# Hybrid RWKV-7 / MoBA / MoE layer on one core: modulation columns moved to the merge, z tiles ordered by head group with the preparation between them, attention projection in three passes of parts

## The chip, the cores and the metric

One core of a Trainium2 chip runs the whole layer in one program. The metric is the device time of one execution in microseconds (us), lower is better.

## The reference, cut to what matters

512 tokens, D = 1024, float32 throughout. The change touches the first third (projection and RWKV preparation) and the merge.

```python
mod = silu(c) @ w_ada + b_ada                 # 6 x 1024 columns: shift1 scale1 gate1 shift2 scale2 gate2
h = rms_norm(x, ln1_g) * (1 + scale1) + shift1
z = h @ w_in                                  # 1792 RWKV columns, 1536 attention columns, 2048 gate columns
y_a = rwkv7_time_mix(z_rwkv)                  # token shift; decay, rate and gate LoRAs; recurrence over 64-wide heads
y_b = moba_attention(z_att)                   # q, k, v for 8 heads of 64
merged = sigmoid(z_g[:, :D]) * (y_a @ w_br_rwkv) + sigmoid(z_g[:, D:]) * (y_b @ w_br_moba)
x = x + gate1 * (merged @ w_out)
h2 = rms_norm(x, ln2_g) * (1 + scale2) + shift2
x = x + gate2 * hierarchical_moe(h2)          # 32 experts, top 2 of a group
```

Only shift1 and scale1 (columns n = 0 to 3 of twelve blocks of 512) are needed before z. gate1, shift2, scale2 and gate2 (n = 4 to 11) are first used after the merge.

## The kernel before

Each engine has an instruction list written out by hand; they meet only through counted semaphores, so on each engine the order of the code is the order of execution. SyncE (SP) issues the large loads in one fixed order (`items`), each waiting until the buffer's last reader has finished.

**Start.** x is squared, scaled and transposed into `hT` (features on partitions). The modulation columns are multiplied on VectorE (`ada_step`, L891 to L896: block k of w_ada times c[k], added up), and summed over partitions by TensorE (`ada`, L1402/L1403 for n < 4; for n >= 4 one full matmul by ones, L1409, after GpSimd has added two halves, L773; VectorE then copies the sum, L910).

**z tiles.** `Z_TILES` = 12, 13, then 0 to 11: two LoRA input tiles, four r, four k and four v tiles. Every float32 operand is split into a high part (ScalarE copy to float32r, L511) and a low part (VectorE subtraction, L932), and a product is three float32r matmuls, high x high, high x low, low x high (`three_passes`, L1427): 24 matmuls of 128x512 a tile. Weights are split for 512 columns at a time (`cut_z_item`). ScalarE takes a tile out of PSUM scaled (L543), VectorE adds the shifted tokens (L958). Between the tiles VectorE runs the modulation columns n = 4 to 9.

**Attention projection and preparation.** VectorE puts `hT` together again from its parts (L969), then 12 `att_tile`s of 128 tokens x 512 columns run as plain float32 matmuls (L1468, 8 each, which the trace shows as 16 instructions), and between them the RWKV preparation for each of the four head pairs `ct`: two LoRA matmuls (`lora`, L1475), decay scan (L978), squares and bonus (L1494, L1501), reciprocal (L991), eight products, and the transposes of four operands for four token tiles (L1511), copied out by VectorE and ScalarE in turn. The scratch `xs` of the preparation is the memory of `x`, which the high part of h (`x_r`) overlays; so h must be whole before preparation begins.

**Then** `decay_end2` and `DECAYS` (L1017, L1021) and the masking of the solve (L1037) start the recurrence; it is followed by the group norm, attention, and the **merge**: for j = 0 to 15 a `project` (12 matmuls) and a `gate` (24 matmuls), ScalarE's sigmoid, VectorE's product (L1156, L1158) and the splitting of the next weights (`cut_item`, `cut_branch_weights`). TensorE does project 0, 1, gate 0, 1, then project and gate in turn. A bank of project j is reused by j + 2, which waits for VectorE's `mg_v`. After that the output projection, the routing and 32 experts, whose weights stream in.

Of the kernel before, what the change touches and what calls it, by code (L numbers as in the profile page):

```python
# [16 lines left out]
P = 128  # L17
SEQ, D = 512, 1024
# [66 lines left out]
def hybrid_layer(nc, A, out):  # L85
# [5 lines left out]
    with ctx:  # L91
# [3 lines left out]
        def pool_of(stack):  # L95
# [5 lines left out]
        mod = keep("mod", [P, 8, 512])  # L101

        NRING = 3
        parts_stack = ExitStack()
        sbr = pool_of(parts_stack)
        x_r, ring_r, hT_r, zr_r = (sbr(n, shape, f32r) for n, shape in (
            ("x_r", [P, KT, 512]), ("ring_r", [P, NRING, KT, 512]), ("hT_r", [P, KT, SEQ]), ("zr_r", [P, 14, SEQ])))
        mid_r = sbr("mid_r", [P, 2 * CT * SEQ + TT * 3 * W], f32r)
        tokm_r = sbr("tokm_r", [P, TT, CT, 4, P], f32r)
        parts_stack.close()  # L110
        x = keep("x", [P, TT, D])
# [31 lines left out]
        ADA_ORDER = [0, 2, 1, 3, 4, 5, 6, 7, 8, 9, 10, 11]  # L143
        ada_turn = ADA_ORDER.index

        def ada_acc(n):
            at = ada_turn(n)
            tiles_of = ((2, 2), (2, 3)) if at % 2 == 0 else ((3, 2), (3, 1)) if at < 11 else ((3, 2), (1, 3))
# [43 lines left out]
        zeros = sb("zeros", [P, 256])  # L192
        first.close()
# [54 lines left out]
        s_bias2, ada_sum = sem("s_bias2"), sem("ada_sum")  # L248
        ring_in = [sem(f"ring_in{i}") for i in range(NRING + 3)]
# [35 lines left out]
        lora_mm, lora_act, sq_act, ss_mm, ss_act = sem("lora_mm"), sem("lora_act"), sem("sq_act"), sem("ss_mm"), sem("ss_act")  # L285
        scan_done, exp_act, eprev_in = sem("scan_done"), sem("exp_act"), sem("eprev_in")
        bonus_in, bonus_mm, forms_done = sem("bonus_in"), sem("bonus_mm"), sem("forms_done")
        turn_mm, turn_v, turn_a, prep_done = sem("turn_mm"), sem("turn_v"), sem("turn_a"), sem("prep_done")
# [5 lines left out]
        w_in = A["w_in"].rearrange("(k p) n -> p k n", p=P)  # L294
        w_ada = A["w_ada"].rearrange("(k p) n -> p k n", p=P)

        ada_items = [(w_ada[:, :, 512 * n:512 * n + 512], ada_in, 2 * at + 2) for at, n in enumerate(ADA_ORDER)]
        z_items = [(w_in[:, :, 3 * W:RW_COLS], z_mm, 2)]
        z_items += [(w_in[:, :, 512 * j:512 * j + 512], z_mm, 4 * j + 6) for j in range(3)]
        att_items = [(w_in[:, :, RW_COLS + 512 * j:RW_COLS + 512 * j + 512], att_mm, TT * (j + 1)) for j in range(3)]  # L300

        items, first_slots, at_of = [], [], {"ada": [], "z": [], "att": []}
        of = {"ada": ada_items, "z": z_items, "att": att_items}
        for kind, slot in [("ada", 2), ("ada", 3), ("z", 0), ("ada", 5), ("ada", 2), ("z", 1), ("ada", 3), ("ada", 2), ("z", 0), ("ada", 3),
                           ("z", 1), ("ada", 2), ("ada", 3), ("ada", 2), ("att", 0), ("ada", 2), ("att", 1), ("ada", 2), ("att", 0)]:
            items.append(of[kind][len(at_of[kind])])
            at_of[kind].append(len(items) - 1)
            first_slots.append(slot)
        ADA_AT = [at_of["ada"][ada_turn(n)] for n in range(12)]
        Z_AT, ATT_AT = at_of["z"], at_of["att"]  # L310

        w_gate = w_in[:, :, RW_COLS + ATT_COLS:]
# [6 lines left out]
        slot_of = first_slots + [2, 4, 3, 0, 4, 1, 4, 0]  # L319
        nth_in_slot = [slot_of[:i].count(v) + 1 for i, v in enumerate(slot_of)]  # L320
# [6 lines left out]
        def slot_flat(v, ring=ring, tokm=tokm):  # L327
            if v == 5:
                return zr[:, 0:KT, :].rearrange("p k n -> p (k n)")
# [11 lines left out]
        Z_CUTS = 2 * 4 + KT  # L341
        Z_CUT_FREE = (0, 0, 2, 6)
        Z_CUT_AFTER = {3: 2, 7: 3}
        z_cut_count = lambda n: 2 * n + (KT if n else 0)
        cut_count = lambda n: Z_CUTS + 2 + 2 * n + (KT if n == 5 else 0)
        lo_count = lambda n: cut_count(n) - 2

        def z_cut_views(n):

            return (mid_r[:, KT * 512 * (n % 2):KT * 512 * (n % 2) + KT * 512].rearrange("p (k n) -> p k n", k=KT), ring_r[:, slot_of[Z_AT[n]], :, :])  # L350
# [19 lines left out]
        Z_TILES = [12, 13] + list(range(12))  # L370
# [4 lines left out]
        def _(sp):  # L375
            for t in range(TT):
                sp.dma_start(x[:, t, :], A["x"][P * t:P * t + P, :]).then_inc(s_sum[t], 16)
            for i, (src, _, _) in enumerate(items):
# [3 lines left out]
                if i == Z_AT[1]:  # L382
                    sp.dma_start(lora_wa[0:64, :], A["w_lora_up"]).then_inc(s_lora_w, 16)
                    sp.dma_start(lora_wa[64:128, :], A["a_lora_up"]).then_inc(s_lora_w, 16)
                if i == ATT_AT[1]:
                    sp.wait_ge(h_whole, KT)
                    sp.dma_start(lora_g, A["g_lora_up"]).then_inc(s_lora_w, 16)
# [1545 lines left out]
```

## Time and profile before

| | |
|---|---|
| runs, median (lowest to highest) | 1175.75 us (1172.56 to 1345.8) |
| the profiled execution | 1170.77 us, span 1168.8 us |
| mean granted TensorE clock | 0.937 |
| busy share of the span: PE, DVE, ACT, POOL | 86%, 39%, 25%, 17% |
| chain that ended last | PE 58%, DMA 27%, DVE 9%, ACT 3%, issue 2% |
| DMA | 285.58 MB, mean 244 GB/s |

The span is the profiled execution from first to last instruction; the 2 us beside it are outside. PE is matmul, PEld the weight loads that run beside it, DVE VectorE, ACT ScalarE, POOL GpSimd, SP SyncE. A matmul's shown duration includes its way through the array: the pace is the distance between two starts.

### The profile page before, as it was taken

What the parts mean: (1) busy time and instruction counts of PE and PEld (TensorE: products, weight loads), DVE (VectorE), ACT (ScalarE), POOL (GpSimd) and SP (SyncE); (2) the same over time, 40 slices, a digit from 0 to 9 for tenths busy, and PEclk for the clock granted to TensorE, in tenths of its full rate; (3) what the DMA queues carried; (4) which work ended last, traced back from release to release, by engine and by line L of the source; (5) the groups of instructions that cost most, each with busy time, mean ns of one, the idle gap of its engine ahead of it and who ended that gap; (6) DMA issues with size and microseconds to landing.
All of it is one profiled execution on the core that took longest, in us unless ns stands there. A gap on an engine that the chain in (4) does not pass through costs nothing.

```text
span 1168.8 us, 17930 instructions
## 1 busy us (share of the span) xinstructions
PE 1006.4 (86%) x7872; PEld 615.4 (53%) x7872; DVE 460.1 (39%) x740; ACT 289.9 (25%) x498; POOL 194.7 (17%) x209
## 2 busy tenths in 40 slices
PE   3699899989899789999996599998888878878886
PEld 3577544479896567888785233333333333323332
DVE  3777678763634764142466321111011111111116
ACT  6432243314142684130332111111110011101110
POOL 1000000063394640000000111110011110111101
PEclk9799999999897989999998699999899999989999
DMA  9857524100003002321448699999999999999994
GB/s 356 306 187 278 193 76 162 50 5 5 4 4 144 2 7 73 144 90 72 170 190 331 218 411 405 404 395 405 401 407 418 413 408 402 406 409 417 408 404 193
DMA packets 57359, 285.58 MB, mean 244 GB/s; under 512 B 7995, under 2 KB 13259, under 8 KB 44865
## 3 DMA queue, kind: packets, MB, share of 16 engines
q1 hardware_dynamic: 51216, 272.81, 59.3%
q0 software_dynamic: 5056, 8.31, 2.2%
q10 hardware_dynamic: 1008, 3.31, 0.7%
q8 instruction: 63, 1.03, 0.4%
q14 instruction: 16, 0.12, 0.0%
HBM read 276.19 MB, written 16.25 MB: 250 GB/s over the span
## 4 chain that ended last, share of the span: by engine, by line
PE 58%; DMA 27%; DVE 9%; ACT 3%; issue 2%; SPq 0%; POOL 0%; DVEq 0%; ACTq 0%; POOLq 0%
DMA w_tok<-in_w 24%; PE banks L1427 20%; PE banks L1831 11%; PE banks L1468 7%; PE banks L1845 4%; DMA tokm<-in_w_ada 2%; PE banks L1558 1%; PE banks L1560 1%; PE banks L1573 1%; DVE tokm L896 1%; PE banks L1700 1%; DMA picked<-h_table,slot_rows 1%; DVE ring L1037 1%; PE banks L1594 1%; DVE hid L1347 1%
## 5 line engine op out<-in xcount | busy, mean ns | idle before, releaser
L1831 PE MATMUL banks<-w_ring,xT 128*64 128x512 f32 x336 | 154.0, 613 | 24.7 <-DMA w_qkv<-in_w 12.6
L1347 DVE TENSOR_TENSOR hid<-banks,silu_a 64x512 f32<-64x512 f32 x32 | 22.2, 693 | 256.5 <-ACT silu_a L741 256.5
L741 ACT ACTIVATE silu_a<-banks 64x512 f32<-64x512 f32 x32 | 18.9, 591 | 409.3 <-PE banks L1832 409.3
L1335 DVE SCALAR_TENSOR_TENSOR mod<-banks,row_weight,mod 64x512 f32<-64x512 f32 x64 | 47.8, 747 | 165.8 <-PE banks L1845 164.7
L1831 PEld LDWEIGHTS banks<-w_ring,xT 128*64 128x64 f32 x336 | 46.3, 141 | 124.0 <-issue 124.0
L1845 PE MATMUL banks<-w_ring,hidT 128*64 128x512 f32 x352 | 93.7, 681 | 10.4 <-ACT hidT L745 10.4
L1831 PE MATMUL banks<-w_ab,xT 128*64 128x512 f32 x176 | 84.7, 638 | 17.8 <-DMA w_tok<-in_w 17.1
L1427 PE MATMUL banks<-x_r,ring_r 128*128 128x512 f32 x240 | 94.8, 395 | 0.6 <-DVE tokm_r L932 0.6
L834 POOL DMA_INDIRECT y_rows<-mod,slot_rows x30 | 27.7, 922 | 401.6 <-DVE mod L1335 401.6
L1832 PE MATMUL banks<-w_tok,xT 128*64 128x512 f32 x176 | 84.9, 639 | 0.0
L1468 PE MATMUL banks<-ring,hT 128*128 128x512 f32 x192 | 84.7, 594 | 0.0
L1832 PE MATMUL banks<-w_ring,xT 128*64 128x512 f32 x176 | 82.2, 622 | 0.0
L1832 PE MATMUL banks<-w_qkv,xT 128*64 128x512 f32 x160 | 72.1, 604 | 0.0
L1831 PEld LDWEIGHTS banks<-w_ab,xT 128*64 128x64 f32 x176 | 25.1, 147 | 72.6 <-issue 71.7
L1468 PEld LDWEIGHTS banks<-ring,hT 128*128 128x128 f32 x192 | 36.0, 190 | 45.3 <-issue 44.6
L1845 PEld LDWEIGHTS banks<-w_ring,hidT 128*64 128x64 f32 x352 | 26.4, 154 | 61.3 <-issue 47.9
L1427 PE MATMUL banks<-x_r,mid_r 128*128 128x512 f32 x112 | 48.0, 429 | 9.6 <-DVE hT_r L932 8.9
L1427 PEld LDWEIGHTS banks<-x_r,ring_r 128*128 128x128 f32 x240 | 45.8, 191 | 10.9 <-DVE tokm_r L932 1.0
L1427 PE MATMUL banks<-x_r,tokm_r 128*128 128x512 f32 x128 | 49.8, 389 | 0.0
L1824 PEld LDWEIGHTS banks<-consts,picked 64*128 64x128 f32 x256 | 30.6, 200 | 36.4 <-issue 24.3
L600 ACT ACTIVATE ring<-banks 128x512 f32<-128x512 f32 (+1 forms) x64 | 33.1, 517 | 57.6 <-PE banks L1573 27.5
L1824 PE MATMUL banks<-consts,picked 64*128 64x64 f32 x256 | 35.1, 278 | 11.7 <-DMA picked<-h_table,slot_rows 11.7
(357 smaller groups left out, 2041.6 us busy)
## 6 DMA issues: line engine op xcount, KB each, us to landing
w_ring<-in_w SPq DMA_DIRECT2D x54, 2048.0 KB, 35.6
w_tok<-in_w SPq DMA_DIRECT2D x21, 2048.0 KB, 38.7
w_ab<-in_w SPq DMA_DIRECT2D x11, 2048.0 KB, 35.1
w_qkv<-in_w SPq DMA_DIRECT2D x10, 2048.0 KB, 39.1
ring<-in_w_ada SPq DMA_DIRECT2D x7, 2048.0 KB, 9.0
ring<-in_w_in SPq DMA_DIRECT2D x7, 2048.0 KB, 10.4
tokm<-in_w_ada SPq DMA_DIRECT2D x4, 2048.0 KB, 14.1
tokm<-in_w_in SPq DMA_DIRECT2D x3, 2048.0 KB, 12.8
```

The source lines that it names most:

```text
L600: act.activation(dst.rearrange("p h n -> p (h n)"), src, ACT.Copy).then_inc(solve_a[k], 1)
L741: act.activation(silu_a[:, :], bank[2][0:SLOTS, :], ACT.Silu).then_inc(silu_done, 1)
L834: pool.indirect_dma_start(y_rows, IOA(slot_rows[:, 1, e:e + 1].bitcast(u32), 0), ys[:, e % 2, :], None, bounds_check=2 * SEQ - 1, oob_is_e ...
L896: ins = dve.scalar_tensor_tensor(acc, w[:, k, :], c_, acc, ALU.mult, ALU.add)
L1335: dve.scalar_tensor_tensor(dst[:, 512 * n:512 * n + 512], bank[5 + n][SLOTS * n:SLOTS * n + SLOTS, :], weight_of(e), gate2[:, n, :], ALU.m ...
L1347: dve.tensor_tensor(hid[:, :], bank[3][SLOTS:P, :], silu_a[:, :], ALU.mult).then_inc(hid_v, 1)
L1427: mm = pe.matmul(dst, a[i][:, k, col_a], b[l][:, k, col_b], start=(k == 0 and n == 0), stop=(k == nk - 1 and n == 2))
L1468: mm = pe.matmul(bank[6 + j % 2][:, :], hT[:, k, (j % TT) * P:(j % TT) * P + P], w[:, k, :], start=(k == 0), stop=(k == KT - 1))
L1824: mm = pe.transpose(turned(b)[:, k, :], picked[0:SLOTS, b, k:D:KT], ident[0:SLOTS, 0:SLOTS])
L1831: pe.matmul(bank[2][0:SLOTS, :], xT[:, b, k, :], w1[:, k, :], start=(k == 0), stop=(k == KT - 1))
L1832: mm = pe.matmul(bank[3][SLOTS:P, :], xT[:, b, k, :], w3[:, k, :], start=(k == 0), stop=(k == KT - 1))
L1845: mm = pe.matmul(bank[5 + n][SLOTS * n:SLOTS * n + SLOTS, :], hidT[:, k, :], w2[:, k, 512 * n:512 * n + 512], start=(k == 0), stop=(k == 3))
```

## The change

Three things are done together.

1. **Modulation columns n = 4 to 11.** They are no longer computed between the z tiles. In the merge SyncE loads 64 pieces of 128x512 (256 KB) into six buffers; VectorE multiplies and adds each straight into `mod` (`ada_piece`, four per j, ahead of the wait for that j's sigmoid), and TensorE sums a column over partitions after every second gate (`ada_rows`), waiting for its eight pieces; ScalarE copies it out (`ada_copy`). GpSimd's zeroing of `mod` and the load of b_ada move from the start to after the rotary embedding.
2. **z tiles by head group.** The weights are stored by the host as one block per load: the LoRA columns, then for each ct its k, r, v columns (384), then six attention blocks of 256. A block of three tiles is computed for each ct; the preparation of ct runs in the block after. Its scratch is ring slot 2 (`xp`), so h stays in parts. The transposes of ct come two blocks later between quarters of a z tile, all copied out by ScalarE through one bank. Three banks serve the z tiles instead of four.
3. **Attention projection in parts.** 24 units (6 column blocks x 4 token tiles) of 8 x 3 float32r matmuls of 128x256, where h is the stationary operand; each block of weights is split as above. h is put together again at the end by GpSimd (two additions of 128x2048), and VectorE waits for it ahead of `decay_end2`.

```diff
-        ADA_ORDER = [0, 2, 1, 3, 4, 5, 6, 7, 8, 9, 10, 11]
+        ADA_ORDER = [0, 2, 1, 3]
+        xp = [ring[:, 2, i, :] for i in range(8)]
+        FIRST = [("ada", 0, R1), ("ada", 2, T0), ("z", 0, R0), ("ada", 1, ZR), ("ada", 3, R2), ("z", 1, QF), ("z", 2, R0), ("z", 3, QF), ("att", 0, R1),
+                 ("z", 4, R0), ("att", 1, R0), ("att", 2, MF), ("att", 3, R1), ("att", 4, R0), ("att", 5, MF)]
+        FREE_FOR = {("z", 1): (first_turned, KT), ("z", 2): (z_mm, 2), ("z", 3): (z_mm, 5), ("att", 0): (ada_in, 2), ("z", 4): (z_mm, 8),
+                    ("att", 1): (z_mm, 14), ("att", 3): (att_mm, 2), ("att", 4): (att_mm, 4), ("att", 5): (att_mm, 6)}
...
-        Z_TILES = [12, 13] + list(range(12))
+        Z_TILES = [12, 13] + [4 * a + ct for ct in range(CT) for a in (1, 0, 2)]
+        z_bank = lambda j: bank[4 + j % 3]
 SyncE:
+            def ada_pieces(first, last):
+                for q in range(first, last):
+                    if q >= NADA:
+                        sp.wait_ge(ada_used, q - NADA + 1)
+                    n, k = 4 + q // KT, q % KT
+                    sp.dma_start(ada_buf[:, q % NADA, :], w_ada[:, k, 512 * n:512 * n + 512]).then_inc(ada_ld[q % NADA], 16)
...
+                if i in (2, 4, 5, 6):
+                    at = (2, 4, 5, 6).index(i)
+                    ada_pieces(ADA_Q[at - 1] if at else 0, ADA_Q[at])
 ScalarE:
+            for b in range(4):
+                ct, kind, n = b - 1, "z" if b < 3 else "att", b + 2 if b < 3 else 0
+                if b:
+                    decay_in(ct)
+                    if b >= 2:
+                        turn_copy(b - 2, 0)
+                    rate_in(ct)
...
+                scaled(2 + 3 * b)
+                if b:
+                    key_norm(ct)
+                cut_first(kind, n, 0)
+                if b:
+                    decays(ct)
+                scaled(3 + 3 * b)
+                cut_first(kind, n, 1)
+                scaled(4 + 3 * b)
...
+            def ada_copy(n):
+                act.wait_ge(ada_mm, n + 1)
+                act.activation(mod[:, n - 4, :], bank[4 + n % 4][:, :], ACT.Copy).then_inc(ada_out, 1)
 GpSimd:
+            pool.wait_ge(att_mm, 12)
+            for half in (slice(0, 4), slice(4, 8)):
+                pool.tensor_tensor(hT[:, half, :], h_hi[:, half, :].bitcast(f32), h_lo[:, half, :].bitcast(f32), ALU.add).then_inc(h_whole, 1)
 VectorE:
+                if b:
+                    decay_sums(ct)
+                    keys(ct)
+                shifted(2 + 3 * b)
+                if b >= 2:
+                    value_bonus(b - 2)
+                cut_first(kind, n, 0)
+                if b:
+                    key_direction(ct)
+                shifted(3 + 3 * b)
+                cut_first(kind, n, 1)
+                if b:
+                    hats(ct)
+                shifted(4 + 3 * b)
+                if b:
+                    ended_forms(ct)
...
+            dve.wait_ge(h_whole, 2)
...
             for j in range(2 * KT):
                 ct = j % KT
+                for q in range(4 * j, 4 * j + 4):
+                    ada_piece(q)
                 dve.wait_ge(mg_sig, j + 1)
 TensorE:
+            def turn(ct, t):
+                if t == 0:
+                    pe.wait_ge(forms_done, ct + 1)
...
+            def att_unit(u):
...
+                for k in range(KT):
+                    mm = three_passes(bank[4 + g % 3][:, at:at + 256], (h_hi, h_lo), w, k, slice(P * t, P * t + P), slice(0, 256))
...
+            for b in range(4):
+                pe.wait_ge(cut_v, z_cut_count(b + 1) + 2)
+                for a in range(3):
+                    j = 2 + 3 * b + a
+                    if j >= 3:
+                        pe.wait_ge(z_shifted, j - 2)
+                    for i in range(4):
+                        mm = z_part(j, range(2 * i, 2 * i + 2))
...
+                        if a == 0 and b >= 2:
+                            turn(b - 2, i)
...
+            def ada_rows(n):
+                pe.wait_ge(ada_used, KT * (n - 3))
...
                     gate(KT * b + ct)
+                    if ct % 2:
+                        ada_rows(4 + (KT * b + ct) // 2)
```

`keys`, `key_direction`, `hats`, `ended_forms` hold the instructions that preparation had before (two products by scalars now on ScalarE as `key_factors`). The program also sets the descriptor scratch of GpSimd's DMAs to 4096 bytes.

## Rows read from the trace of the kernel before

**Rows 1.** The span by stage: z tiles, gap, attention projection, merge, experts.
```profile
core 0: us, PE busy (x) PEld busy (x) DVE busy (x) ACT busy (x) POOL busy (x), PEclk, DMA share, GB/s
59.96:123.72 63.76, 63.76 (x273) 51.39 (x274) 45.03 (x62) 19.21 (x20) 6.46 (x5) 1.00 0.64 231
...
132.82:237.90 105.08, 102.02 (x278) 46.24 (x278) 76.99 (x102) 40.28 (x56) 4.24 (x2) 1.00 0.34 119
...
444.99:570.49 125.50, 125.45 (x552) 103.54 (x552) 40.00 (x38) 29.38 (x32) 0.00 (x0) 1.00 0.21 75
...
658.90:1168.80 509.90, 430.98 (x1944) 171.30 (x1944) 88.90 (x117) 50.65 (x96) 61.23 (x62) 0.94 0.96 386
```

**Rows 2.** The chain that ended last: start us, us, what.
```profile
162.05 6.87 PE banks L1468 x16
...
196.52 1.06 PE banks L1475 x4
...
204.65 0.86 PE banks L1501 x2
...
444.99 125.47 PE banks L1427 x552
```

**Rows 3.** Timeline of TensorE, short matmuls: start us, us, instruction.
```profile
45.99 0.36 PE L1403 MATMUL banks<-small,tokm 128*128 128x1 f32 x2
46.22 0.36 PE L1402 MATMUL banks<-small,tokm 128*128 128x1 f32 x2
...
159.79 0.14 PEld L1511 LDWEIGHTS banks<-consts,ahat 128*128 128x128 f32 x1
159.90 0.14 PEld L1511 LDWEIGHTS banks<-consts,zr 128*128 128x128 f32 x1
```

**Rows 4.** Timeline of VectorE: the splitting of the first large weight block.
```profile
55.42 4.49 DVE L932 TENSOR_TENSOR ring_r<-ring,mid_r 128x2048 fp32r<-128x2048 f32 x2 [1.02 <-ACT mid_r L511]
```

**Rows 5.** Groups by line and shape, first 170 us: busy us, mean ns.
```profile
L896 DVE SCALAR_TENSOR_TENSOR tokm<-ring,small,tokm 128x512 f32<-128x512 f32 x36 | 24.4, 748 | 0.0
...
L511 ACT ACTIVATE mid_r<-ring 128x2048 fp32r<-128x2048 f32 x6 | 11.1, 1905 | 0.0
...
L543 ACT ACTIVATE zr<-banks,cols 128x512 f32<-128x512 f32 x14 | 9.5, 688 | 52.9 <-PE banks L1427 50.0 <-DVE cols L954 2.9
...
L991 DVE RECIPROCAL x<-x 128x512 f32<-128x512 f32 x1 | 3.4, 3354 | 0.0
...
L569 ACT ACT_TABLE_LOAD x2 | 2.6, 1283 | 0.0
L978 DVE TENSOR_TENSOR_SCAN x<-consts,x 128x512 f32<-128x512 f32 x2 | 2.4, 1222 | 4.7 <-ACT x L564 4.7
L932 DVE TENSOR_TENSOR ring_r<-ring,mid_r 128x1024 fp32r<-128x1024 f32 x2 | 2.4, 1218 | 0.0
```

**Rows 6.** Timeline from the last attention tile to the first masking.
```profile
230.83 7.03 PE L1468 MATMUL banks<-ring,hT 128*128 128x512 f32 x16
...
240.98 0.71 DVE L1017 COPY decay_end<-decay_end 64x16 f32<-64x16 f32 x4
...
243.94 1.28 DVE L1037 TENSOR_TENSOR ring<-banks,consts 128x512 f32<-128x512 f32 x2
```

**Rows 7.** Timeline of GpSimd: start of the group norm, and a 128x2048 operation.
```profile
379.85 1.28 POOL L812 TENSOR_TENSOR ahat<-ahat,x 128x512 f32<-128x512 f32 x1 [14.38 <-DVE x L1102]
...
419.31 4.53 POOL L819 TENSOR_TENSOR hT_r<-hT,x_r 128x2048 fp32r<-128x2048 f32 x1 [11.42 <-ACT x_r L511]
```

**Rows 8.** Timeline of VectorE in the first gates of the merge.
```profile
451.44 0.69 DVE L1156 TENSOR_TENSOR zr<-zr,banks 128x512 f32<-128x512 f32 x1 [6.50 <-ACT zr L684]
453.24 4.49 DVE L932 TENSOR_TENSOR tokm_r<-tokm,ring_r 128x2048 fp32r<-128x2048 f32 x2 [1.11 <-ACT ring_r L511]
457.65 0.68 DVE L1156 TENSOR_TENSOR zr<-zr,banks 128x512 f32<-128x512 f32 x1
```

**Rows 9.** DMA issues from 430 to 470 us: KB each, us to landing.
```profile
tokm<-in_w_in SPq DMA_DIRECT2D x1, 2048.0 KB, 7.9
```

More of the change, by code:

```diff
@@ new lines, in hybrid_layer, with land @@
+        BUF_OF = {(kind, n): v for kind, n, v in FIRST}
+        NTH_OF = {(kind, n): sum(w == v for _, _, w in FIRST[:i]) + 1 for i, (kind, n, v) in enumerate(FIRST)}
+        Z_N = [256] + [384] * 4
+        MIX_AT = {("z", n): KT * sum(Z_N[:n]) for n in range(5)}
+        MIX_AT.update({("att", n): KT * (sum(Z_N) + 256 * n) for n in range(6)})
+        mix_n = lambda kind, n: Z_N[n] if kind == "z" else 256
+        def land(eng, kind, n):
+            eng.wait_ge(ring_in[BUF_OF[kind, n]], 16 * NTH_OF[kind, n])
@@ new lines, in _ @@
+            decay_in(3)
+            turn_copy(2, 0)
+            rate_in(3)
+            squared(3)
+            turn_copy(2, 1)
+            key_factors(3)
+            cut_first("att", 1, 0)
+            cut_first("att", 1, 1)
+            att_copy(0)
+            turn_copy(2, 2)
+            turn_copy(2, 3)
+            key_norm(3)
+            decays(3)
+            att_copy(1)
+            cut_first("att", 2, 0)
+            cut_first("att", 2, 1)
+            att_copy(2)
+            att_copy(3)
@@ L582, in _ @@
+            cut_first("att", 3, 0)
+            cut_first("att", 3, 1)
+            turn_copy(3, 0)
+            att_copy(4)
+            turn_copy(3, 1)
+            turn_copy(3, 2)
+            att_copy(5)
+            turn_copy(3, 3)
+            cut_first("att", 4, 0)
+            cut_first("att", 4, 1)
+            att_copy(6)
+            att_copy(7)
+            cut_first("att", 5, 0)
+            cut_first("att", 5, 1)
+            for g in range(8, 12):
+                att_copy(g)
             for half in range(2):
@@ new lines, in _ @@
+            decay_sums(3)
+            keys(3)
+            cut_first("att", 1, 0)
+            cut_first("att", 1, 1)
+            value_bonus(2)
+            key_direction(3)
+            hats(3)
+            ended_forms(3)
+            for n in (2, 3):
+                cut_first("att", n, 0)
+                cut_first("att", n, 1)
+            value_bonus(3)
+            for n in (4, 5):
+                cut_first("att", n, 0)
+                cut_first("att", n, 1)
+            dve.wait_ge(h_whole, 2)
@@ new lines, in key_squares, with bonus @@
+            def key_squares(ct):
+                pe.wait_ge(prep_a, 9 * ct + 3)
+                if ct:
+                    pe.wait_ge(prep_a, 9 * ct - 3)
+                pe.matmul(bank[2][:, :], const("head_ones"), xp[2], start=True, stop=True).then_inc(prep_mm, 1)
+            def bonus(ct):
+                pe.wait_ge(bonus_in, ct + 1)
+                if ct:
+                    pe.wait_ge(prep_done, ct)
+                pe.matmul(bank[3][:, :], const("head_ones"), xp[5], start=True, stop=True).then_inc(prep_mm, 1)
@@ L1471, in lora @@
-            def lora(ct):
-                for i, rows in enumerate((slice(0, 64), slice(64, 128))):
-                    if ct:
-                        pe.wait_ge(lora_act, 2 * ct - 1 + i)
-                    pe.matmul(bank[i][:, :], lora_wa[rows, P * ct:P * ct + P], zr[rows, 12, :], start=True, stop=True).then_inc(lora_mm, 1)
-            ada(9)
-            att_tile(0)
-            pe.wait_ge(ada_out, 6)
-            pe.wait_ge(s_const, 16)
-            pe.wait_ge(s_act_in, 1)
-            pe.wait_ge(s_lora_w, 32)
@@ L1513, in _ @@
+            turn(2, 0)
+            att_unit(0)
+            key_squares(3)
+            turn(2, 1)
+            att_unit(1)
+            turn(2, 2)
+            att_unit(2)
+            turn(2, 3)
+            bonus(3)
+            for u in range(3, 9):
+                att_unit(u)
+            for t in range(TT):
+                turn(3, t)
+                att_unit(9 + t)
+            for u in range(13, 6 * TT):
+                att_unit(u)
             pe.wait_ge(att_out, 12)
             pe.wait_ge(prep_done, CT)
-            pe.wait_ge(turn_v, 2 * CT)
@@ L1753, in gate @@
                 mm.then_inc(mg_mm, 1)
+            def ada_rows(n):
+                pe.wait_ge(ada_used, KT * (n - 3))
+                if n >= 8:
+                    pe.wait_ge(ada_out, n - 7)
+                pe.matmul(bank[4 + n % 4][:, :], one.to_broadcast([P, P]), mod[:, n - 4, :], start=True, stop=True).then_inc(ada_mm, 1)
             for b in range(2):
```

455 lines of the change are left out of this document (230 added, 225 removed).

## The prediction, written before the changed kernel ran

> **What bounds the kernel now.** I read the busy time by stage first. From 60 to 124 us (z tiles) TensorE is busy without a gap; from 133 to 238 (attention projection with the preparation) 102 of 105 us; in the merge 125.45 of 125.5 us [rows 1]. VectorE is busy for 45 of 64, 77 of 105 and 40 of 125 us there. So in all three stages the change touches, TensorE's instruction list is the clock: work taken off VectorE is worth nothing by itself, work added to VectorE costs only where TensorE comes to wait for it, and every matmul added or removed counts in full. From 659 us on the DMA engines are 96% busy [rows 1]; but the expert loads depend on the merge's end (the buffers are read, and their first users run, only after it), so whatever the merge ends earlier or later shifts the end by as much. The chain then gives unit prices: a merge matmul 125.47/552 = 0.2273 us, a z tile (24) 5.46, a float32 attention tile 6.87, a pair of LoRA matmuls 1.06, a float32 matmul of 512 columns 0.86 [rows 2].
>
> **Start.** The block that gates z tile 2 is split for 384 instead of 512 columns: two subtractions of 1.75 (3/4 of the way by size between 1.22 [rows 5] and the 4.49 of two large ones [rows 4]) in place of 2.25 each, started about 0.4 earlier. Tile 2 starts at 58.5 instead of 59.96: gain 1.4.
>
> **TensorE work from tile 2 to the last unit.** 12 tiles 65.5; 4 LoRA pairs 4.2; 8 matmuls for squares and bonus 6.9; 16 groups of transposes, four each at 0.11 [rows 3] plus entry, 0.5: 8; and the attention units. Their price is the main unknown: 576 float32r matmuls of 128x256, each with a new 128x128 weight load. From below: the columns alone, half of 0.2273 = 0.114, as the starts of transposes are 0.11 apart, loads and 128 columns together [rows 3]. From above: no load hidden. A matmul with one column is nearly only its load, and two of them pass in 0.23 us, so a load is some 0.115 [rows 3]; 0.115 + 0.107 for the columns = 0.22. Loads were hidden behind 512 columns, since 0.2273 is far under 0.115 + 0.213, and 0.115 very nearly fits behind 256 columns; I take 0.117, close to the transposes, 67.2 us in all. The plain tiles cost 12 x 6.87 = 82.4; gain 15. The eight column sums of the modulation (0.86 each, five of them here among the z tiles, three later) leave this stretch, 6.9. Sum of the new work: 65.5 + 4.2 + 6.9 + 8 + 67.2 = 151.8.
>
> A rule speaks against this. "TensorE: Matmul & The Clock Gate" of the Trainium skill, Part 3 (The mechanism), says that a weight load overlaps a running matmul only when their row groups differ; here they never do. By it the units would cost 576 x 0.22 = 127 us. The merge's pace contradicts it at 512 columns.
>
> **Waits in it.** Preparation now sits between z tiles, and the transposes of ct (two blocks later, after the first quarter of the tile) wait for `forms_done`. I walked through one block after its LoRA pair, at time 0. ScalarE: two sigmoids, square, two factors, 3.5. VectorE: scan and subtraction 3.0, keys to 4.9, shift of tile 5 at 7.0 (tile ends 5.46, scaled 0.69 [rows 5]). ScalarE: square root with its table (1.28 [rows 5]) 8.3, first half of the split 9.8, three exponentials with a table 12.9. VectorE: subtraction to 11.6, reciprocal (3.35 [rows 5]) and its neighbours to 16.1, shift, second half to 18.6, six products to 22.0, shift 22.8, last products 24.2. TensorE has only 3 x 5.46 + 2 x 0.86 + 1.06 = 19.2, then a quarter tile to 20.6: it waits 3.6. In the next block VectorE's turn takes 25.2 from one `forms_done` to the next, because `rate_in` queues behind a transposed tile's copy, and TensorE again waits 4.0; after the third block, with nothing put before the transposes, 4.3. With 0.7 at the last bonus: 12.6. Bounds 0 (VectorE one instruction ahead) and 24 (twice). Last unit: 58.5 + 151.8 + 12.6 = 223 us, against 237.9.
>
> **From the last unit to the masking.** Before: 243.94 - 237.86 = 6.1 [rows 6]. Now GpSimd must first add h together, two operations of 128x2048. The same shape took 4.53 [rows 7]: 9.1; VectorE, which was free to go at once, waits for it. Then `decay_end2` and DECAYS, 240.98 to 243.94 = 3.0 [rows 6], and a semaphore: 12.3. The cover of these 9.1 us is nothing: TensorE's first forms take 4 us of them and then wait for the masking. So masking starts at 223 + 12.3 = 235.5 against 243.9: **gain 8.4**. GpSimd's next work (square sums, not needed until the second half of the recurrence) also starts earlier than before; its zeroing of `mod` and its load lie between the rotary embedding and the group norm, where it waited 14.4 us for VectorE [rows 7]: nothing.
>
> **Merge, work added.** The eight column sums come back here, seven before the last gate's end, 0.86 each: 6.0. VectorE gets 64 products of 0.75 [rows 5], each waiting for the one before: 0.78, 3.1 us for each j of 8.2 us of TensorE time. Room there is on average (40 of 125 us busy [rows 1]), but TensorE's wait (`ada_rows` after gates 1, 3, ...) asks for the eighth piece at a fixed point, and the splits of weights stand ahead of it in VectorE's list:
> - n = 4: gate 0 ends near 450.6, product at 451.4, split 453.2 to 457.7 [rows 8], pieces 4 to 7 until 460.8; gate 1 ends at 456.2. Wait 4.6.
> - n = 7: the split after j = 6 waits for ScalarE's copy (after project 7), ends 8.5 us after project 7 began; with four pieces, 3.9 after gate 7.
> - n = 8: two quarter splits of the branch weights (2.4) and four pieces after gate 8: 2.4 late.
> - n = 5, 6, 9, 10, 11: nothing late by 1 to 7 us.
> Sum 11; bounds 0 (TensorE reaches these points late anyway) and 22 (every one of eight 2.8). While TensorE waits, project j + 2 waits behind it, and ScalarE's sigmoid after that. The first pieces queue behind a 2 MB load that lands in 7.9 [rows 9], near 447, and are used until 450.5, before the first product: free. The last sum runs while the last sigmoid and product do: free. **Loss 17.** DMA: the 16 MB move from a stretch at 64% to one at 21% [rows 1]: nothing.
>
> **Sum.** 1170.8 - 8.4 + 17 = 1179.4 against the profiled execution. The runs shown begin 1.8 above it and their median lies 5 above; I add 2: **1181 us**. 2% of the time, 23 us, is about what a measurement tells from no change.
>
> **Rivals.**
> - *VectorE keeps up* (the waits among z tiles and in the merge mostly vanish, 10 of 12.6 and 9 of 11): 1162. For it: VectorE was at 73% in the old stage [rows 1], and the chain through it is a few us from fitting. Against: one block's list alone is some 19.5 us busy in 19.2.
> - *VectorE or ScalarE is later than I walked* (each wait doubled in the z blocks): 1194. For it: GpSimd, DMA and dependent instructions only lengthen chains. Against: all durations are from rows.
> - *Weight loads are not hidden behind 256 columns* (slower than before): in the attention units 576 x (0.22 - 0.117) = 59 more, 1240; two passes a matmul, should the short form not run at one, would come to 0.2273, 1244. It decides over 2% slower from a pace of 0.143 on. Against: rows 3, where load and 128 columns take 0.11 together. This is where the rule of the skill would show.
> - *The change doesn't do what it says*: the h restoration is not waited for (VectorE's wait already satisfied): 9 less, 1172. Against: its operations start only after the last unit.
>
> **How the numbers follow.** Forecast 0.55, own range 1172 to 1190. VectorE keeps up 0.2; later than walked 0.14; loads not hidden 0.07; restoration free 0.04. The range reaches from the first rival's edge to the second's, 1163 to 1197, and leaves out the unhidden loads and half the tails. Faster by over 2% (under 1152) needs both waits and the restoration gone: 0.03. Slower by over 2% (over 1199): loads not hidden and the worst of late VectorE, 0.09. Within: 0.88.
>
> **What would show it.** In the new profile: attention matmuls starting 0.117 apart; TensorE idle before transposes by VectorE's last forms three times for about 4; last unit near 223; GpSimd 9 us and VectorE waiting for it; masking near 235.5; TensorE waiting in the merge for the multiply-add line at n = 4, 7, 8; the merge taking 142 instead of 125.5. I am wrong if VectorE's waits lie elsewhere, if the pace at 256 columns is over 0.14, or if the expert stage doesn't shift along.

## The result and the profile after

The changed kernel takes **1195.4 us** (median of 4 runs, 1192.0 to 1198.2) against 1174.2 for the kernel before on the same chip: ratio **1.0195, 95% interval 1.0146 to 1.0243**. One of the four runs of before, 1345.8, was a slow one and is not in the ratio; the median of the other three is 1172.6. An unedited repeat of it on another occasion gave 1.020 (1.0139 to 1.0262). The forecast was 1181, no change that can be told; it is slower by about 2%, and whether by more or less than 2% can't be told from these intervals. The profiled execution takes 1195.3, its span is 1193.5 us, 24.7 above that of before.

I read the profile after against the walk of the prediction, stage by stage. First the span by stage, with the columns of [rows 1]: from last attention matmul to masking, masking to gate 0, the merge, and what follows it.

```profile
229.64:241.69 12.05, 3.96 (x256) 3.82 (x256) 2.97 (x6) 0.54 (x1) 11.73 (x5) 0.83 0.16 39
...
447.81:597.74 149.93, 137.18 (x567) 108.82 (x568) 86.48 (x102) 32.77 (x39) 0.00 (x0) 0.97 0.52 175
597.74:640.00 42.26, 40.24 (x180) 32.76 (x179) 26.55 (x38) 15.28 (x28) 1.80 (x1) 1.00 0.65 249
```

Each boundary against before: masking starts at 241.6 (before 243.9), gate 0 at 447.8 (445.0), the last sigmoid at 597.7 (570.5), the end at 1193.5 (1168.8). So the parts are −2.3, +5.2, +24.4 and −2.6: together 24.7. The merge is the place; the stage before it should have gained 8.4 and gained 2.3. In [rows 1] the merge has TensorE busy for 125.45 of 125.5 us and the clock at 1.00; here 137.2 of 149.9, and the clock at 0.97.

Second, TensorE's waits (what was waited for: us in total, times, longest):

```profile
PE banks L1908 <- DVE mod L1285: 12.7, 4, 4.8
PE banks L1703 <- DVE ring L1165: 11.8, 5, 9.5
PE banks L1598 <- DVE ring L1102: 9.8, 3, 3.5
...
PE banks L1589 <- DVE zr L1079: 0.9, 1, 0.9
```

L1908 is the column sum of a modulation block, which waits for VectorE's eighth multiply-add (L1285): 12.7 us in four waits, where 11 were forecast. L1598 is the transposes waiting for the last form (L1102): three waits of 3.3 on the mean (2.9, 3.4, 3.5) and 0.9 at the bonus, 10.7 where 12.6 were forecast. These are very nearly the waits of the walk. In the merge they are 4.8 at n = 4, 1.25 at n = 6, 4.4 at n = 7 and 2.3 at n = 8. L1703 is the first transposed forms waiting behind the masking, as foreseen.

Third, the granted clock around those waits: the stretch with the wait, the one right after it, and the same pair for the second wait.

```profile
95.57:101.20 5.63, 2.72 (x11) 1.35 (x10) 5.49 (x11) 2.66 (x3) 0.00 (x0) 0.99 0.77 279
101.20:107.00 5.80, 5.79 (x25) 4.90 (x26) 1.78 (x2) 2.39 (x4) 0.00 (x0) 0.72 0.00 0
107.00:127.50 20.50, 17.15 (x73) 12.30 (x71) 16.59 (x20) 13.82 (x17) 0.00 (x0) 1.00 0.00 1
127.50:133.00 5.50, 5.47 (x22) 4.49 (x23) 1.80 (x2) 2.38 (x4) 0.00 (x0) 0.69 0.00 0
```

TensorE idles for 2.9 us, and then works at full occupancy but at 0.72 of its clock. A mean of 0.72 over 5.8 us is 3.3 us at the lower level, 1.2 GHz, and the rest at 2.4. It recovers by itself, and the next wait brings it down again (0.69). The third wait does the same (0.91 over 150 to 170 us). Before, the clock is 1.00 in all these stretches [rows 1]. The lines of TensorE at the first of them:

```profile
97.89 0.40 PE L1559 MATMUL banks<-x_r,mid_r 128*128 128x512 f32 x1
101.21 0.48 PE L1598 MATMUL banks<-consts,zr 128*128 128x128 f32 x1 [2.92 <-DVE ring L1102]
...
102.55 0.63 PE L1559 MATMUL banks<-hT_r,mid_r 128*128 128x512 f32 x1
102.97 1.05 PE L1559 MATMUL banks<-x_r,mid_r 128*128 128x512 f32 x2
103.83 0.63 PE L1559 MATMUL banks<-hT_r,mid_r 128*128 128x512 f32 x1
```

Matmuls of 512 columns start 0.43 apart (102.55, 102.97, then two to 103.83), where [rows 2] give 0.2273.

Fourth, the chain through the merge, where the same is seen on single instructions (start, us, what):

```profile
461.29 0.76 DVE mod L1285
...
462.15 0.76 DVE mod L1285
...
463.81 2.08 PE banks L1908 x2
...
484.79 0.57 issue
485.36 0.76 DVE mod L1285
486.13 14.74 DMA ada_buf<-in_w_ada
500.90 0.76 DVE mod L1285
...
501.76 0.76 DVE mod L1285
502.56 1.12 PE banks L1908 x2
503.69 10.94 PE banks L1559 x48
...
524.44 2.07 PE banks L1908 x2
...
545.79 1.12 PE banks L1908 x2
...
563.26 0.86 PE banks L1908 x2
```

The same column sum takes 0.86 where TensorE doesn't wait (n = 9), 1.12 after a short wait (n = 6 and 8) and 2.08 after a long one (n = 4 and 7). VectorE's multiply-adds start 0.86 apart, where the prediction had 0.78; four pieces take 3.4 us instead of 3.1, which is part of why the waits at n = 4 and 7 are longer than forecast. The granted clock around the sums n = 4, 7 and 8:

```profile
460.00:472.00 12.00, 8.19 (x22) 5.86 (x23) 6.96 (x10) 0.00 (x0) 0.00 (x0) 0.72 0.57 175
522.00:530.00 8.00, 5.56 (x16) 3.82 (x17) 5.68 (x8) 0.00 (x0) 0.00 (x0) 0.79 0.72 217
541.00:552.00 11.00, 8.69 (x37) 6.52 (x37) 10.65 (x11) 4.25 (x4) 0.00 (x0) 1.00 0.31 97
```

By the same reckoning as above, 0.72 over 12 us and 0.79 over 8 us are 6.7 and 3.4 us at 1.2 GHz, which cost half of that: 5.1 us. Behind the waits of 1.25 and 2.3 the clock stays at 1.00. The wait at n = 6 was not in the forecast: VectorE waits for pieces that were issued at 486.1 and arrive 14.7 us later. Two 2 MB loads stand right ahead of them on SyncE's queue:

```profile
480.79 2.90 SPq L412 DMA_DIRECT2D ada_buf<-in_w_ada  x4
484.12 0.38 SPq L438 DMA_DIRECT2D ring<-in_w_br_moba  x1
484.54 0.51 SPq L438 DMA_DIRECT2D tokm<-in_w_gate  x1
486.13 10.24 SPq L412 DMA_DIRECT2D ada_buf<-in_w_ada  x6
```

The merge adds up: 125.5 as before, 6.0 for seven sums, 12.7 of waits, and 5.7 that TensorE is busy longer over the same matmuls (137.2 against 125.45 + 6.0). The clock's rows give 5.1 of these 5.7.

### The profile page after: what moved, and what is told of

Its sections match the earlier page's. It is cut to its first block, busy times and chain, and to the rows that moved or that the text cites. A ratio compares the mean times of both kernels' runs of the same rounds, so it can differ in the third digit from the quotient of the medians.

```text
span 1193.5 us, 18828 instructions
## 1 busy us (share of the span) xinstructions
PE 1004.1 (84%) x8256; PEld 657.5 (55%) x8256; DVE 459.8 (39%) x722; ACT 316.1 (26%) x537; POOL 191.5 (16%) x203
## 4 chain that ended last, share of the span: by engine, by line
PE 41%; DMA 25%; issue 21%; DVE 8%; ACT 3%; POOL 1%; SPq 0%; DVEq 0%; POOLq 0%; ACTq 0%
DMA w_tok<-in_w 23%; PE banks L1559 12%; PE banks L1990 11%; PE banks L2004 3%; PE banks L1707 1%; PE banks L1709 1%; PE banks L1722 1%; DMA ada_buf<-in_w_ada 1%; DVE tokm_r L1030 1%; DVE mod L1285 1%; DMA picked<-h_table,slot_rows 1%; PE banks L1849 1%; POOL hT L875 1%; PE banks L1743 1%; PE banks L1908 1%
## 5 line engine op out<-in xcount | busy, mean ns | idle before, releaser
L1990 PE MATMUL banks<-w_ring,xT 128*64 128x512 f32 x336 | 150.6, 602 | 24.1 <-DMA w_qkv<-in_w 12.7
L1990 PE MATMUL banks<-w_ab,xT 128*64 128x512 f32 x176 | 87.2, 653 | 21.5 <-DMA w_tok<-in_w 20.8
L2004 PE MATMUL banks<-w_ring,hidT 128*64 128x512 f32 x352 | 87.1, 640 | 10.4 <-ACT hidT L850 10.4
L1991 PE MATMUL banks<-w_tok,xT 128*64 128x512 f32 x176 | 87.4, 654 | 0.0
L1991 PE MATMUL banks<-w_ring,xT 128*64 128x512 f32 x176 | 80.4, 611 | 0.0
L1559 PE MATMUL banks<-x_r,ring_r 128*128 128x512 f32 x192 | 77.3, 402 | 0.5 <-DVE tokm_r L1030 0.5
L1559 PE MATMUL banks<-ring_r,hT_r 128*128 128x256 f32 (+1 forms) x224 | 68.9, 331 | 2.0 <-DVE zr_r L1030 2.0
L1285 DVE SCALAR_TENSOR_TENSOR mod<-ada_buf,small,mod 128x512 f32<-128x512 f32 x64 | 48.0, 750 | 12.4 <-DMA ada_buf<-in_w_ada 7.5
L1983 PEld LDWEIGHTS banks<-consts,picked 64*128 64x128 f32 x256 | 30.7, 200 | 36.1 <-issue 24.3
L1559 PE MATMUL banks<-ring_r,x_r 128*128 128x256 f32 x256 | 48.0, 290 | 0.0
L1559 PEld LDWEIGHTS banks<-ring_r,hT_r 128*128 128x128 f32 x224 | 43.0, 192 | 6.5 <-issue 2.8
L875 POOL TENSOR_TENSOR hT<-x_r,hT_r 128x2048 f32<-128x2048 f32 x2 | 9.0, 4508 | 228.6 <-PE banks L1559 228.6
```

Of the source, the lines that this page charges most:

```text
L875: pool.tensor_tensor(hT[:, half, :], h_hi[:, half, :].bitcast(f32), h_lo[:, half, :].bitcast(f32), ALU.add).then_inc(h_whole, 1)
L1285: dve.scalar_tensor_tensor(mod[:, n, :], ada_buf[:, q % NADA, :], small[:, 8 + k:9 + k], mod[:, n, :], ALU.mult, ALU.add).then_inc(ada_use ...
L1559: mm = pe.matmul(dst, a[i][:, k, col_a], b[l][:, k, col_b], start=(k == 0 and n == 0), stop=(k == nk - 1 and n == 2))
L1983: mm = pe.transpose(turned(b)[:, k, :], picked[0:SLOTS, b, k:D:KT], ident[0:SLOTS, 0:SLOTS])
L1990: pe.matmul(bank[2][0:SLOTS, :], xT[:, b, k, :], w1[:, k, :], start=(k == 0), stop=(k == KT - 1))
L1991: mm = pe.matmul(bank[3][SLOTS:P, :], xT[:, b, k, :], w3[:, k, :], start=(k == 0), stop=(k == KT - 1))
```

## The experiments

The theory (**A**): a wait of TensorE costs its length and then a stretch at 1.2 GHz, so the waits of the z tiles cost 10.7 + 5.1 and those of the merge 12.7 + 5.7. The rival (**B**): a wait costs its length alone, and the rest is something else (VectorE's 64 products and the DMAs beside TensorE, or where an execution's clock happens to fall). A difference between two of the ratios below is uncertain by 5 to 7 us (an estimate from their intervals), so the totals decide little between A and B, and I read the stages in the profiles beside them.

**The sums later.** Each column sum of the merge goes one pair of gates later (the last, n = 11, stays behind the last gate), so that VectorE has two more tiles of time; the copies move with them.

```diff
-                    if ct % 2:
-                        ada_rows(4 + (KT * b + ct) // 2)
+                    if ct % 2 and KT * b + ct > 1:
+                        ada_rows(3 + (KT * b + ct) // 2)
+            ada_rows(11)
```

> One edit to the changed kernel: each of the eight sums over partitions comes two gates later in TensorE's list (n = 4 after gate 3, ..., n = 10 and 11 after gate 15), the copies out likewise, so that no piece is awaited. Theory A (each wait costs its length and, after it, a stretch at half clock): the four waits of 12.7 us for the multiply-adds go and three clock dips of 3.4 us with them, 5.1 us; the merge falls from 150 to about 132, the time by 18 to about 1177. Theory B (waits cost only their length): by 12.7, to about 1183. Rival C (supply: pieces 22 and 23 land late and VectorE's list is the bound): TensorE then waits for the product instead, and the time falls by 5 or less.

Measured 1178.5 us, ratio 1.0062 (1.0040 to 1.0084). No wait for L1285 is left in the merge, and the clock is 1.00. One new wait of 1.5 us appears, for VectorE's product. The rows show the merge here, the merge of the changed kernel with the same margins, and the new wait:

```profile
443.00:576.00 133.00, 131.53 (x566) 106.22 (x567) 86.39 (x102) 32.64 (x38) 0.00 (x0) 1.00 0.58 198
```
```profile
448.00:598.00 150.00, 137.25 (x568) 108.63 (x567) 86.48 (x102) 33.03 (x39) 0.00 (x0) 0.97 0.52 174
```
```profile
PE banks L1560 <- DVE zr L1294: 1.5, 1, 1.5
```

From first to last sigmoid it takes 126.8 us against 144.1 and, before, 119.7. Of the 7.1 that stay over before, the six sums that now stand ahead of the last sigmoid are 5.2 (n = 10 and 11 come after it) and the new wait 1.5; 0.4 is not accounted for. VectorE is just as busy (86.4) and DMA moves as much: neither costs the 12 to 17 us by itself. 17.3 us go from the merge. By A it should be 12.7 + 5.7 for the waits and the clock, and 0.9 for the seventh sum, less the new 1.5: 17.8. By B it is 12.1. So the stage speaks for A; the whole moves by 0.0133 or 15.6 us, between the two.

**The modulation left out.** The product with c for these eight columns is left out: pieces, multiply-adds, sums and copies.

```diff
-                    ada_pieces(ADA_Q[at - 1] if at else 0, ADA_Q[at])
...
-                if j and j % 2 == 0:
-                    ada_copy(3 + j // 2)
...
-                for q in range(4 * j, 4 * j + 4):
-                    ada_piece(q)
...
-                    if ct % 2:
-                        ada_rows(4 + (KT * b + ct) // 2)
```

> The changed kernel without the eight modulation columns: no pieces are loaded, multiplied or summed (gate1, shift2, scale2 and gate2 are then the bias alone, and their product with c is left out). Theory A: from the first sigmoid of the merge to the last the time falls from 144 to the 120 of before, since the whole loss there is 7 sums (6.0), the waits (12.7) and the dips of the clock after them (5.1): 1171. If part of the loss in the merge came from the new order of the weights in memory or from the DMA engines' state, it would stay above 120.

1167.1 us, ratio 0.9964 (0.9939 to 0.9988). First to last sigmoid is 119.68, exactly the 119.68 of before. So the whole of the merge's loss is the modulation, and none of it the new order of the weights.

**Waits filled.** Nothing is taken away: 13 matmuls into a bank that is about to be overwritten stand ahead of TensorE's waits, 3.0 us of work at 0.2273 each. (In `turn`, for ct = 1 and 2, they also wait for the bank's last copy.)

```diff
 def ada_rows(n):
     if n >= 8:
         pe.wait_ge(ada_out, n - 7)
+    if n in (4, 6, 7, 8):
+        for _ in range(13):
+            pe.matmul(bank[4 + n % 4][:, :], h_hi[:, 0, 0:P], h_hi[:, 0, :], start=True, stop=True)
     pe.wait_ge(ada_used, KT * (n - 3))
...
 # in turn(ct, 0), ct < 3
+    for _ in range(13):
+        pe.matmul(bank[7][:, :], h_hi[:, 0, 0:P], h_hi[:, 0, :], start=True, stop=True)
     pe.wait_ge(forms_done, ct + 1)
```

> The waits stay as they are, but TensorE is kept busy: ahead of the waits for the last forms (three) and for the multiply-adds (n = 4, 6, 7, 8) stand 13 float32r matmuls of 128x512 each (2.96 us) whose result is thrown away. Theory A (clock): the dips at half clock among the z tiles and in the merge go, six of 3.4 us, 1.7 each: the time falls by 5 to 10, to about 1187. Theory B (waits only): no gain, and up to 3 us more where the filling is longer than the wait: 1195 to 1198.

1186.3 us, ratio 1.013 (1.0107 to 1.0154), 7.6 below the changed kernel, with more work in it. The stretches after the waits, the merge, and all that lies between z tile 2 and the last unit; then that last stretch in the changed kernel:

```profile
101.00:107.00 6.00, 6.00 (x31) 4.75 (x30) 4.09 (x6) 2.55 (x5) 0.00 (x0) 1.00 0.33 137
...
127.50:133.00 5.50, 5.08 (x29) 4.10 (x28) 2.44 (x4) 2.88 (x5) 0.00 (x0) 1.00 0.00 0
...
445.00:590.00 145.00, 139.68 (x600) 111.91 (x598) 86.43 (x103) 35.39 (x43) 0.00 (x0) 1.00 0.51 171
...
61.90:227.30 165.40, 163.60 (x1000) 140.66 (x998) 86.45 (x96) 83.48 (x111) 0.04 (x1) 1.00 0.18 67
```
```profile
59.80:229.64 169.84, 159.03 (x961) 137.25 (x959) 86.41 (x96) 83.41 (x111) 0.01 (x1) 0.97 0.18 66
```

1.00 where 0.72 and 0.69 stood. GpSimd starts on h at 227.3 instead of 229.6, and the merge (first to last sigmoid) takes 141.6 instead of 144.1. This is what B can't give: the waits' ends are set by VectorE as before, and what differs is the clock behind them.

GpSimd's start moves by only 2.4 because z tile 2 starts later in this execution, at 61.9 instead of 59.8; TensorE's clock ahead of it is 0.55 from 50 to 60 us, where the changed kernel has 0.67. From tile 2 to the last unit the stretch takes 165.4 instead of 169.8: 4.4 of the 5.1 us come back. In the merge the filling of 2.96 is longer than the waits at n = 6 (1.25) and n = 8 (2.3), which adds 2.4; so a gain of 2.5 means that 4.9 of the 5.7 come back. Together that is 9.3 of 10.8. B would have no gain among the z tiles and a loss of 2.4 in the merge. The clock of 65 to 220 us is 0.97 in all six profiles that have the three waits, and 1.00 in all five (before, transposes later, waits filled, and the two with all three edits) whose waits there are 2.0 us or shorter, so it isn't where an execution's clock happens to fall. So it is shown that the clock costs time, and its size within 1.5 us of what A says.

**Transposes later.** The transposes of ct go between the quarters of the block's second z tile instead of its first, and those of ct = 2 behind the second attention unit; the copies and the bonus move with them.

```diff
-                        if a == 0 and b >= 2:
+                        if a == 1 and b >= 2:
                             turn(b - 2, i)
...
-                    if a == 1 and b:
+                    if a == 2 and b:
                         bonus(b - 1)
...
-            turn(2, 0)
             att_unit(0)
+            att_unit(1)
+            turn(2, 0)
```

> One edit to the changed kernel: the transposes of a head pair come one z tile later (between quarters of the second tile of the block, after two attention units for the third pair), with their copies, the value product and the bonus matmul moved along. Theory A: the waits for the last forms (9.8 us in three) and the three dips of 3.4 us at half clock after them (5.1) mostly go: the last attention unit ends 11 to 15 us earlier, the time falls to about 1182. Theory B (waits only): by 9, 1186. Rival C (VectorE and ScalarE's chain of one block is as long as TensorE's work, so the wait comes back at another place): within 4 us.

1187.5 us, ratio 1.0119 (1.0081 to 1.0157): 8.9 less. The waits for L1102 are gone, and ScalarE's copies ask for 4.8 us in four short waits instead, with no fall of the clock (columns as above, and the window 60 to 221 us):

```profile
PE banks L1596 <- ACT tokm L573: 4.8, 4, 1.6
```
```profile
60.00:221.00 161.00, 154.19 (x952) 132.00 (x951) 86.17 (x96) 82.97 (x109) 0.00 (x0) 1.00 0.19 69
```

GpSimd starts 7.5 us earlier and masking begins at 234.2 (241.6). Four waits of 1.2 cost 4.8, three of 3.2 cost 9.8 + 5.1: short waits cost their length, long ones more. By A the stage should shorten by 9.0 (9.8 + 5.1, less 4.8 and less 1.1 in three smaller waits), by B by 3.9; with 7.5 it lies nearer to A, and the 1.5 between is not explained.

**Masking first.** The masking of the first group no longer stands behind the wait for h; `decay_end2` and DECAYS come after it.

```diff
-            dve.wait_ge(h_whole, 2)
+            def decay_forms():
+                dve.wait_ge(h_whole, 2)
...
+                    if half == 0 and ev == "p3":
+                        decay_forms()
```

> One edit to the changed kernel: VectorE masks the first forms ahead of the wait for h to be whole, and makes decay_end2 and DECAYS only in the middle of the first half's levels. Theory A: masking starts some 2 us after the last attention unit instead of 12, 10 us earlier, and the 17 us at half clock that follow the wait go, worth up to 7 more: the time falls by 10 to 17, to 1178 to 1185. Theory B (the wait alone): by 10 less the 3 us of VectorE's work that moved, 1188. Rival C (GpSimd's later work, started by the same event, is the real bound of the recurrence): no change.

1189.3 us, ratio 1.0125 (1.0087 to 1.0164). Masking begins at 231.1, 10.6 earlier, and TensorE waits for it 5.8 instead of 11.8. But little of that reaches the end: the interval touches that of the unedited repeat. By the profile the 10.9 us over the repeat are 6.7 at the doubling sweep, 2.1 when the state chain starts and none (448.0 and 447.7) at the first sigmoid. One part is seen in two rows, the 28.5 us of the sweep here and its 24.3 in the repeat:

```profile
249.30:277.80 28.50, 26.06 (x841) 25.93 (x837) 11.16 (x23) 10.58 (x19) 20.21 (x42) 0.94 0.14 47
```
```profile
256.00:280.30 24.30, 24.30 (x840) 24.30 (x838) 7.38 (x18) 10.60 (x19) 14.32 (x34) 1.00 0.02 4
```

TensorE now waits in the sweep and runs at 0.94, because VectorE does the decay forms inside it. The wait was moved. The forecast of A (10 to 17 us) did not hold: the wait fell away, but the time before the merge did not. Behind the wait of 2.3 us at n = 8 this execution does fall to 1.2 GHz (starts 0.43 apart), where the changed kernel's stayed at 1.00:

```profile
540.30 1.54 PE L1911 MATMUL banks<-mod,small 128*128 128x512 f32 x2 [2.31 <-DVE mod L1288]
...
542.49 0.63 PE L1562 MATMUL banks<-mid_r,ring_r 128*128 128x512 f32 x1
542.92 1.05 PE L1562 MATMUL banks<-mid_r 128*128 128x512 f32 x2
```

**Attention tiles plain.** One float32 matmul in place of the three passes; the products of the low parts are left out.

```diff
-   mm = three_passes(bank[4 + g % 3][:, at:at + 256], (h_hi, h_lo), w, k, slice(P * t, P * t + P), slice(0, 256))
+   mm = pe.matmul(bank[4 + g % 3][:, at:at + 256], x_r[:, k, P * t:P * t + P].bitcast(f32),
+                  w[0][:, k, :].bitcast(f32), start=(k == 0), stop=(k == KT - 1))
```

> The changed kernel with one plain float32 matmul of 128x256 in place of three float32r ones in each step of the attention projection (with the high part of both operands; the low parts' products are left out), all else as it is, the splitting too. Each shows as two instructions. Theory: what counts is columns times passes, so 192 x 0.43 = 82.4 us instead of 576 x 0.120 = 69.1: 13 us slower, about 1208. If a weight load that no longer hides sets the pace, the plain form (384 loads instead of 576) is no slower than 5 us.

1206.4 us, ratio 1.0311 (1.0263 to 1.0359). Masking starts at 256.6, 15.0 later than with the passes; 0.8 of it is a later start of tile 2, so the stage itself is 14.1 longer. The forecast had 15 for this term, and 13 with the measured pace of 0.120. So the three passes are worth about what was said, at this pace of the changed kernel (starts of TensorE's matmuls in a unit):

```profile
195.43 0.28 PE L1559 MATMUL banks<-ring_r,hT_r 128*128 128x256 f32 x1
195.55 0.40 PE L1559 MATMUL banks<-ring_r,x_r 128*128 128x256 f32 x2
195.79 0.28 PE L1559 MATMUL banks<-ring_r,hT_r 128*128 128x256 f32 x1
...
196.51 0.28 PE L1559 MATMUL banks<-ring_r,hT_r 128*128 128x256 f32 x1
```

0.120 from start to start, each with a new load of 128x128.

**All three edits** (sums later, transposes later, masking first).

> The three reorderings together: sums two gates later, masking ahead of the wait for h, transposes one tile later. If they act apart, 16 + 8 + 8 us of the changed kernel's 1195: 1163, under the kernel before (1172). If the dips of the clock only move elsewhere, or GpSimd's work behind the restoration of h becomes the bound of the recurrence, 1170 to 1178.

**1164.7 us, ratio 0.9952 (0.9925 to 0.9979)**: less than either kernel, though only half a percent under before. The span is 1158.6, the clock 1.00 in both stages:

```profile
59.80:221.00 161.20, 154.41 (x948) 131.96 (x947) 86.39 (x97) 83.97 (x110) 0.00 (x0) 1.00 0.19 69
...
440.00:580.00 140.00, 137.43 (x590) 110.36 (x589) 88.98 (x107) 37.99 (x48) 0.00 (x0) 1.00 0.60 207
```

Against before: −18.8 to the masking (225.2), +6.1 from there to gate 0's sigmoid, +7.1 in the merge, −4.7 after it; together −10.2 in the profiled executions. In ratios the three edits alone give 15.6, 8.9 and 8.2, together 32.7; jointly 28.5 (1.0195 − 0.9952 = 0.0243 of 1171), the same within their uncertainty.

**The pieces' places as well.** On top of that, the 2 MB loads stand in SyncE's list where the pieces are ahead of need.

```diff
+ADA_Q = (24, 40, 56, 64)
```

> As the run with all three, and two more pieces of the modulation stand ahead of the 2 MB loads in SyncE's list (24, 40, 56 instead of 22, 38, 54). The wait of VectorE for a late piece (5 us once) goes; TensorE should not have been waiting for it any more, so the same within 2 us. If the product of gate 5, which stands behind that piece in VectorE's list, held TensorE up, 3 us faster.

1166.2 us, ratio 0.9953 (0.9932 to 0.9974): the same. VectorE's waits for pieces in the merge fall from 6.1 us (two) to 3.0 (one), so the order on the queue does set when pieces land. But with the sums one pair later TensorE waits for no piece in either run, and the queue's order is free.

**The changed kernel again**, unedited, to see what of the 24.7 comes back.

> The changed kernel itself once more, unedited. Its stretch from the first masking to the first sigmoid of the merge took 212.0 us in its profile and 205.8 to 209.2 in three edited kernels whose instructions there are the same. If that is where the dips of the clock happen to fall in an execution, the stretch comes out anywhere from 205 to 212 and the time within 3 us of 1195; if it belongs to the kernel, 212 again.

1192.7 us, ratio 1.020 (1.0139 to 1.0262), span 1189.9. Masking at 241.9, first to last sigmoid 143.5, waits of 12.4 and 9.8 for the same lines, and the clock after masking again low:

```profile
242.00:260.00 18.00, 14.23 (x330) 13.67 (x332) 12.41 (x24) 3.38 (x8) 15.64 (x31) 0.64 0.66 229
```

But masking to first sigmoid takes 205.8 here, and 212.0 in the first profile. The same instructions take 205.8 to 209.2 in the kernels with sums later, waits filled, no modulation, plain attention tiles and transposes later, and before has 206.9. The clock over the stretch, in the first profile and in the repeat, tells most of it:

```profile
241.69:453.60 211.91, 187.68 (x4089) 163.91 (x4090) 113.43 (x214) 93.01 (x202) 114.33 (x129) 0.88 0.18 61
```
```profile
241.90:447.70 205.80, 182.26 (x4089) 160.00 (x4090) 113.29 (x215) 93.17 (x202) 114.60 (x129) 0.90 0.18 63
```

TensorE is busy 5.4 us longer over the same matmuls at the lower clock. So the +5.2 of that stretch is of one execution, and isn't the change.

## Why the prediction was wrong

What held, step by step. *What bounds*: TensorE's list, and the expert stage moves along (598.3 us from last sigmoid to end before, 595.8 after, 598.7 in the repeat). *Three passes*: gain 15 said, 14.1 measured over the stage with plain tiles in their place; pace 0.120 for 0.117, 1.7 us in 576. *Weight loads hidden*: yes. This is where the rule of the Trainium skill ("TensorE: Matmul & The Clock Gate", Part 3, The mechanism: a load overlaps a matmul only in another row group) would show. With no load hidden the pace would be 0.22 by [rows 3], and the trace has 0.120, so the rule doesn't hold here. *The waits*: the right instructions at the right places, 10.7 for 12.6 among the z tiles and 12.7 for 11 in the merge; n = 4, 7 and 8 as walked, n = 6 missed. *Restoration of h*: 12.0 for 12.3, all of it uncovered. *Sums*: 0.86 each, as said, 6.0 for seven. *Profiled to median*: 2 us were added for it, and the two differ by 0.1.

Two smaller things were off in themselves. *Start*: tile 2 was priced as waiting for the split of its weights, but TensorE comes to it from the LoRA tiles without a wait, and their matmuls start 0.43 apart until 56.5 us. So its own clock sets this point, which lies between 59.5 and 61.9 in the profiles. And the pace from which unhidden loads would mean over 2% slower is 0.148 by the prediction's own numbers (18 us over 576 matmuls, on top of 0.117), not 0.143; nothing hangs on it.

**The step that failed** is the price of a wait. "Waits in it" and "Merge, work added" counted each wait of TensorE at its length, and the sum took 0.2273, 5.46 and 0.117 from stretches in which the clock was 1.00. The change puts waits of 3 to 5 us into stages whose longest was 2.0, and after each of these TensorE runs at 1.2 GHz: 5.1 us more among the z tiles, 5.7 in the merge, and a slow stretch after the masking, before which TensorE idles 9.5 us in one piece. The filled waits give 9.3 of the 10.8 back. In [rows 1] the clock column stands at 1.00 in each changed stage, which has no long wait, and at 0.94 in the last, which has many; they were read for the busy time alone. A section of the same page of the Trainium skill (HAM oscillation — how this bites in real kernels) describes this for a kernel that waits for DMAs: behind each wait the next burst starts slow. The trace agrees, for waits on VectorE (0.72 and 0.69 behind two of them, 1.00 when they are filled). The prediction used that page for its loads alone.

All misses by size; they should give the 16.1 us between +8.6 forecast and +24.7 profiled (they sum to 15.9, within the rounding of the stages):

| term | forecast | measured | difference |
|---|---|---|---|
| start of tile 2 | 58.5 | 59.8 | +1.3 |
| pace of 576 matmuls | 0.117 | 0.120 | +1.7 |
| waits in the z tiles | 12.6 | 10.7 | −1.9 |
| clock in the z tiles | 0 | 5.1 | +5.1 |
| last unit to masking | 12.3 | 12.0 | −0.3 |
| waits in the merge | 11 | 12.7 | +1.7 |
| clock in the merge | 0 | 5.7 | +5.7 |
| masking to gate 0 | 0 | 5.2 | +5.2, not in the repeat |
| after the merge | 0 | −2.6 | −2.6, not in the repeat |

The clock is 10.8 of it. The repeat has 21.1 in place of 24.7, where the stretches with the same code (masking to gate 0, after the merge) differ by less than 1.2 from before, and the clock remains the largest term. From the last sigmoid to the end, where the matmuls are the same in all kernels, the profiles take 593.6 to 599.4 us, so the −2.6 is within its spread. What stays open is whether the slow stretch after the masking costs anything: the clock there is 0.64, yet the repeat's stretch is no longer than that of before, which had a short slow stretch of its own (0.76 from 249 to 256 us); TensorE is not the only engine that bounds there.

## What to carry to other kernels

Price a wait that a change puts into a busy TensorE stage at its length plus what follows: read the granted clock of the stage before, and if it is 1.00, ask whether the new wait is long enough to lose it. Several short waits, or a consumer that is placed one unit later in TensorE's list, cost less than one long wait; both were tried here, and moving seven sums by one pair of gates was worth 15.6 us. Taking a wait away is worth only what the work behind it can use: masking 10.9 us earlier was worth none at the merge's start in that profile.

## What the hardware showed that was not expected

- TensorE idle for 2.9 us fell to 1.2 GHz for some 3.3 us, and idle for 4.8 us for some 6.7 us; idle for 9.5 us before the first doubling it had 0.54 of its clock from 242 to 256 us in the repeat. Waits of up to 1.6 us left it at 1.00; a wait of 2.3 us at the same place left it at 1.00 in one profile and was followed by 1.2 GHz in another.
- Filling waits with matmuls that nobody reads made the kernel 7.6 us faster by the ratios (uncertain by about 6), and the two stages concerned 6.9 us shorter in the profiles.
- float32r matmuls of 256 columns with a new load each pass in 0.120 us, and those of 512 in 0.2273: the load costs nearly nothing at either size.
- A 256 KB piece issued behind two 2 MB loads on one queue landed after 14.7 us, where the median of the pieces issued from 480 to 500 us is 8.2 and that of all 64 is 3.2.
